# Conv A taken tile by tile with its layer norm between the convolutions, and half of the input loads moved behind the first MLP

## The chip, the cores and the metric

The kernel runs on all 8 cores of one Trainium2 chip. Each core takes one prompt of the batch (2048 positions) and 16 of the 128 sample rows, with the same weights; no core talks to another. The metric is the device time of one execution in microseconds (us), that of the slowest core. PE is the engine of the matmuls, ACT the one of the activations, DVE the one of the element-wise operations, POOL and SP are the engines that issue the transfers (DMAs) of weights and of activations.

## The reference, cut to what matters

Two layers, each with a mixer, an MLP and a gated per-layer input (all rows of the prompt, and one position of each sample):

```
n = rms_norm(h, g_mix);  z = n @ w_in
a_v, a_g, u_b, c_b, c_c, c_x = split(z)          # 384, 384, 256, 384, 384, 384 wide
glu   = a_v * sigmoid(a_g)
ya    = causal_depthwise_conv(glu, conv_a_w) + conv_a_b      # 31 taps
out_a = silu(layer_norm(ya, ln_a_g, ln_a_b))
out_b = (trailing means of u_b - u_b) @ pool_w * pool_scale
out_c = c_b * causal_depthwise_conv(c_c * c_x, conv_c_w)     # 3 taps
h = h + concat(out_a, out_b, out_c) @ w_out
h = h + square(relu(rms_norm(h, g_mlp) @ w_up)) @ w_down
h = h + sigmoid(rms_norm(h, g_ple) @ w_ple_gate) * (p[i] @ w_ple_proj)
```

After the second layer comes a last RMS norm. The last rows of glu, u_b and c_c * c_x are outputs too.

## The kernel before

**Layout and order of work.** The residual H lives in on-chip memory for the whole run, in float32, channels on partitions (8 chunks of 128) and positions along the row. The 2048 positions are four tiles of 512; the 16 samples are a fifth, narrow tile. Work goes in four segments, written (layer, half): (0,0), (0,1), (1,0), (1,1). A first half has tiles 0 and 1, a second half tiles 2, 3 and the sample tile. Each segment runs p1 (the mixer), p2 (the MLP) and p3 (the per-layer input); while p3 ends, the RMS norm of the next segment's tiles is put between its last products.

**Queues.** The order is written by hand: `T.op` emits an instruction on its engine at the place where it is called, and puts waits for the buffers' last writers and readers ahead of it; `T.dma` does so on the queue of SP or POOL. A helper takes the eight accumulator banks (`pb`) in turn. The line of most instructions is that of a helper: L371 is any product with a weight tile, L459 the sum of squares of an RMS norm, L471 and L480 its reciprocal and scaling, L862 the down projection. Weights come through POOL into eight slots (`WS`), as early as a slot comes free.

**Shared memory.** One region, `R`, is the MLP's hidden activation (`HID`) during p2, and everything else at other times: the mixer's buffers, the staging for input tiles (`XST`, two of 2 MB each), for the samples (`XSS`), for the per-layer input (`PS`, one) and for the samples' states (`SST`, one). A buffer of the region waits for whatever overlapped it.

**The prologue** loads parameters, then the four tiles of `xp` through the two `XST` buffers (L433 transposes them into H, ACT and DVE copy them in turn), then the samples, and then runs the first RMS norm.

**p1** first transposes the per-layer input (`p_transposes`, L504; its two tiles share `PS`, so the second load is issued when the first has been transposed). In a second half it then loads and transposes the samples' states (`sample_state_prep`), seven loads one after the other through `SST`. Then come the products for the GLU (`a_proj`, three channel chunks j), the products for u_b and the trailing means on DVE, and the convolution of part A. That is 31 matmuls of 128x512 for each chunk and tile (L678), with a diagonal matrix of weights for each tap. `build_diag` writes the 31 diagonals of a chunk in one DVE instruction (L512) into one of two buffers, `DIAG`. Chunks 0 and 1 stand ready ahead of the segment, chunk 2 is built when chunk 0 has been convolved for both tiles. ACT reads the bank twice (L682, L684), for the values and their squares. After pool_w's products (L699) comes `c_proj(0)`, three products for each tile and a chain on ACT and DVE (L726 to L738). Then the layer norm of all tiles: the sums over channels as matmuls (L770 in float32, L778), a chain over DVE and ACT (L783 to L803), the samples as the last tile. Then `c_proj(1)`, `c_proj(2)` and the output projection.

Of the kernel before, what the change touches and what calls it, by code (L numbers as in the profile page):

```python
# [8 lines left out]
ALU = mybir.AluOpType  # L9
AF = mybir.ActivationFunctionType  # L10
# [8 lines left out]
DA, DB, DC = 384, 256, 384  # L19
# [4 lines left out]
EPS = 1e-6  # L24
# [4 lines left out]
R_CAB, R_LNG, R_LNB, R_PSC, R_CCW = 7, 9, 11, 13, 15  # L29
# [120 lines left out]
class Builder:  # L150
# [225 lines left out]
    def prologue(self):  # L376
        nc, T = self.nc, self.T
# [30 lines left out]
        for c in range(8):  # L408
            bk, bb = self.bank()
# [10 lines left out]
        for l in range(DEPTH):  # L420
            for g in range(4):
                i, h = g // 2, g % 2
                T.dma("pool", [], [self.PWb], self.PW[h * 64:(h + 1) * 64, l, i, h * 64:(h + 1) * 64], self.plw[l, g])
        for t in range(4):
            st, stb = self.XST[t % 2], self.XSTb[t % 2]
            T.dma("sp", [], [stb], st[:], self.xp[t * 512:(t + 1) * 512, :].rearrange("(s p) d -> p s d", p=128))
            for c in range(8):
                bk, bb = self.bank()

                def emit(c=c, bk=bk, st=st):  # L430
                    last = None
                    for s in range(4):
                        last = nc.tensor.transpose(bk[:, s * 128:(s + 1) * 128], st[:, s, c * 128:(c + 1) * 128], self.IDF[:])  # L433
                    return last
                T.op("pe", [stb, self.IDFb], [bb], emit)
                if c % 2 == 0:
                    T.op("act", [bb], [self.Hb[c][t]], lambda c=c, t=t, bk=bk: nc.scalar.copy(
                        self.H[:, c, t * 512:(t + 1) * 512], bk[:]))
                else:
                    T.op("dve", [bb], [self.Hb[c][t]], lambda c=c, t=t, bk=bk: nc.vector.tensor_copy(  # L440
                        self.H[:, c, t * 512:(t + 1) * 512], bk[:]))
        T.dma("sp", [], [self.XSSb], self.XSS[:], self.xs)
        for c in range(8):
            bk, bb = self.bank()
# [139 lines left out]
    def p1(self, l, seg, post_tile):  # L584
# [31 lines left out]
        if seg == 0:  # L616
            for j in range(3):
                T.op("dve", [self.GPb[j][1]], [self.GCb], lambda j=j: nc.vector.tensor_copy(
                    self.GC[:, j, :], self.GBS[:, j, 1024:1054]))
        for i in range(2):  # L620
            if seg == 0:
                T.op("dve", [], [self.USb], lambda: nc.vector.memset(self.US[:, 0:15], 0.0))
# [40 lines left out]
            if stile is not None:  # L663
# [2 lines left out]
                T.op("dve", [self.SMTb, self.STUb, self.INVb], [self.PLSb], lambda i=i: nc.vector.scalar_tensor_tensor(  # L666
                    self.PLS[:, i, :], self.SMT[:, 1, :], self.INVW[:, i:i + 1], self.STU[:, i, 15:31],
                    op0=ALU.mult, op1=ALU.subtract))
        for j in range(3):
            ds = j % 2  # L670
            for t in ptiles:
                bk, bb = self.bank()
                rb = [self.GPb[j][0], self.GPXb[j]] if t.li == 0 else [self.GPb[j][0], self.GPb[j][1]]

                def emit(bk=bk, j=j, t=t, ds=ds):
                    last = None
                    for k in range(31):
                        last = nc.tensor.matmul(bk[:], self.DIAG[ds][:, k, :], self.GBS[:, j, t.lo + k:t.lo + k + 512],  # L678
                                                start=(k == 0), stop=(k == 30))
                    return last  # L680
                T.op("pe", [self.DIAGb[ds]] + rb, [bb], emit)
                T.op("act", [bb, self.PARAMb], [self.YAb[t.li]], lambda bk=bk, j=j, t=t: nc.scalar.activation(  # L682
                    self.YA[t.li][:, j, :], bk[:], AF.Identity, bias=self.prow(j, R_CAB + l)))
                T.op("act", [bb, self.PARAMb], [self.YSb[t.li]], lambda bk=bk, j=j, t=t: nc.scalar.activation(  # L684
                    self.YS[t.li][:, j, :], bk[:], AF.Square, bias=self.prow(j, R_CAB + l)))
            if j == 0:
                self.build_diag(l, 2, 0)
            if stile is not None:
                T.op("dve", [self.STAb, self.CAWTb, self.YASb], [self.YASb], lambda j=j: nc.vector.scalar_tensor_tensor(
                    self.YAS[:, j, :], self.STA[:, j, 30:46], self.CAWT[:, l, j, 30:31], self.YAS[:, j, :],  # L690
                    op0=ALU.mult, op1=ALU.add))
# [1 line left out]
                    self.YAS[:, j, :], self.YAS[:, j, :], self.prow(j, R_CAB + l), None, op0=ALU.add))  # L693
                T.op("dve", [self.YASb], [self.YSSb], lambda j=j: nc.vector.tensor_tensor(
                    self.YSS[:, j, :], self.YAS[:, j, :], self.YAS[:, j, :], op=ALU.mult))
        for i in range(2):
            for t in ptiles:
                bk, bb = self.bank()
# [4 lines left out]
            if stile is not None:  # L703
                t = stile
# [51 lines left out]
                T.op("dve", [self.VSb], [self.STVb], lambda j=j: nc.vector.tensor_copy(self.STV[:, j, 0:2], self.VS[:, 1024:1026]))  # L756

        c_proj(0)
        for t in tiles:
            w = t.w  # L760
            if t.samp:
                ya, yab, ysq, ysb = self.YAS, self.YASb, self.YSS, self.YSSb
            else:
                ya, yab, ysq, ysb = self.YA[t.li], self.YAb[t.li], self.YS[t.li], self.YSb[t.li]
            bs, bsb = self.bank()

            def emit_s(bs=bs, ya=ya, w=w):
                last = None
                for j in range(3):
                    last = nc.tensor.matmul(bs[:, 0:w], self.ONF[:], ya[:, j, 0:w], start=(j == 0), stop=(j == 2))  # L770
                return last
            T.op("pe", [yab, self.ONb], [bsb], emit_s)
            bq, bqb = self.bank()

            def emit_q(bq=bq, ysq=ysq, w=w):
                last = None
                for j in range(3):
                    last = nc.tensor.matmul(bq[:, 0:w], self.ONB[:], ysq[:, j, 0:w], start=(j == 0), stop=(j == 2))  # L778
                return last
            T.op("pe", [ysb, self.ONb], [bqb], emit_q)  # L780
            mean, meanb = self.ring("rs")
            rstd, rstdb = self.ring("rs")
            T.op("dve", [bsb], [meanb], lambda bs=bs, mean=mean, w=w: nc.vector.tensor_scalar(  # L783
                mean[:, 0:w], bs[:, 0:w], 1.0 / DA, None, op0=ALU.mult))
            T.op("dve", [meanb], [rstdb], lambda mean=mean, rstd=rstd, w=w: nc.vector.scalar_tensor_tensor(
                rstd[:, 0:w], mean[:, 0:w], -1.0, mean[:, 0:w], op0=ALU.mult, op1=ALU.mult))
            T.op("dve", [bqb, rstdb], [rstdb], lambda bq=bq, rstd=rstd, w=w: nc.vector.scalar_tensor_tensor(
                rstd[:, 0:w], bq[:, 0:w], 1.0 / DA, rstd[:, 0:w], op0=ALU.mult, op1=ALU.add))
            T.op("dve", [rstdb], [rstdb], lambda rstd=rstd, w=w: nc.vector.tensor_scalar(
                rstd[:, 0:w], rstd[:, 0:w], EPS, None, op0=ALU.add))  # L790
            T.op("act", [rstdb], [rstdb], lambda rstd=rstd, w=w: nc.scalar.activation(rstd[:, 0:w], rstd[:, 0:w], AF.Sqrt))
            T.op("dve", [rstdb], [rstdb], lambda rstd=rstd, w=w: nc.vector.reciprocal(rstd[:, 0:w], rstd[:, 0:w]))
            T.op("dve", [yab, meanb], [yab], lambda ya=ya, mean=mean, w=w: nc.vector.tensor_tensor(
                ya[:, :, 0:w], ya[:, :, 0:w], mean[:, 0:w].unsqueeze(1).broadcast_to([128, 3, w]), op=ALU.subtract))
            T.op("dve", [yab, rstdb], [yab], lambda ya=ya, rstd=rstd, w=w: nc.vector.tensor_tensor(
                ya[:, :, 0:w], ya[:, :, 0:w], rstd[:, 0:w].unsqueeze(1).broadcast_to([128, 3, w]), op=ALU.mult))
            for j in range(3):
                sig, sigb = self.ring("sig")
                T.op("act", [yab, self.PARAMb], [sigb], lambda ya=ya, sig=sig, j=j, w=w: nc.scalar.activation(  # L799
                    sig[:, 0:w], ya[:, j, 0:w], AF.Sigmoid, bias=self.prow(j, R_LNB + l), scale=self.prow(j, R_LNG + l)))  # L800
                T.op("act", [yab, self.PARAMb], [yab], lambda ya=ya, j=j, w=w: nc.scalar.activation(  # L801
                    ya[:, j, 0:w], ya[:, j, 0:w], AF.Identity, bias=self.prow(j, R_LNB + l), scale=self.prow(j, R_LNG + l)))
                T.op("dve", [yab, sigb], [self.MIXb[j][t.li]], lambda ya=ya, sig=sig, j=j, t=t, w=w: nc.vector.tensor_tensor(  # L803
                    self.MIX[:, j, t.lo:t.lo + w], ya[:, j, 0:w], sig[:, 0:w], op=ALU.mult))
        c_proj(1)
        c_proj(2)
        if seg == 1:
# [109 lines left out]
    def program(self):  # L917
# [88 lines left out]
```

How the kernel before makes its waits and increments, by code:

```python
    def _wait(self, e, evs):  # L73
        best = {}
        kn = self.known[e]
        for (sem, val, src) in evs:
            k = id(sem)
            if kn.get(k, 0) >= val:
                continue
            if k not in best or best[k][1] < val:
                best[k] = (sem, val)
        for k, (sem, val) in best.items():
            self.eng[e].wait_ge(sem, val)
            kn[k] = val
            self.nwait += 1
# [24 lines left out]
    def op(self, e, reads, writes, emit):  # L110
        if self.dry:
            return None
        self._wait(e, self.deps(e, reads, writes))
        ins = emit()
        self.cnt[e] += 1
        self.nins += 1
        ins.then_inc(self.sem[e], 1)
        ev = (self.sem[e], self.cnt[e], e)
        self.record(ev, reads, writes)
        return ev
# [1 line left out]
    def dma(self, q, reads, writes, out, in_, **kw):  # L122
        if self.dry:
            return None
        i = self.dnext[q]
        self.dnext[q] = (i + 1) % len(self.dsem[q])
        slot = self.dsem[q][i]
        evs = self.deps("dma:" + q, reads, writes)
        if slot[1] > 0:
            evs.append((slot[0], slot[1], "dma"))
        self._wait(q, evs)
        slot[1] += 16
        self.eng[q].dma_start(out=out, in_=in_, **kw).then_inc(slot[0], 16)
        ev = (slot[0], slot[1], "dma")
        self.record(ev, reads, writes)
        return ev
```

## Time and profile before

| what | us |
|---|---|
| median of 3 runs, lowest and highest | 2400.27, 2279.73, 2531.09 |
| the profiled execution, its own time | 2282.59 |
| its span (slowest core, from first to last instruction) | 2281.4 |
| spans of the eight cores | 2270.0 to 2281.4 |
| PE busy, DVE busy, ACT busy, POOL busy | 1832.2, 988.6, 595.9, 367.5 |

Busy times are sums over the whole span on the slowest core; a wait costs time only where it lies on the chain of work that ends last. Start times below count from the first instruction of that core.

### The profile page before, as it was taken

Reading aid. Unit: us, or ns where it says so; the run is one execution under the profiler, and the core shown is the slowest. Engines: PE = TensorE matmul, PEld = TensorE weight load, DVE = VectorE, ACT = ScalarE, POOL = GpSimd, SP = SyncE. Lnnn points to the kernel's source line nnn. Section 1 sums busy time; section 2 is a strip of 40 time slices with the busy share of each in tenths; the row PEclk is TensorE's granted clock in tenths of the full one; section 3 lists DMA queues with packets and bytes.
Section 4 is the critical chain, followed back from the end, with each engine's and each line's share of the span. In section 5 each row is a group of like instructions: output and inputs, shape, how many; then the busy total and the mean of one; then the engine's idle time right before and its main releaser. Section 6 shows DMA issues by size and latency. Waiting matters only on the chain.

```text
span 2281.4 us, 28142 instructions; the slowest of 8 cores (2270.0 to 2281.4 us)
## 1 busy us (share of the span) xinstructions
PE 1832.2 (80%) x9462; PEld 855.0 (37%) x9462; DVE 988.6 (43%) x1568; ACT 595.9 (26%) x1108; POOL 367.5 (16%) x434
## 2 busy tenths in 40 slices
PE   0697789998497669998789679998639856999974
PEld 0443334443243334444334234443224322444433
DVE  0464555106544454413654554315654355431165
ACT  0413323103223323201422323202421332330033
POOL 2010112222010112222110112122101011222110
PEclk9799889999698789999989789999858977999986
DMA  5442558686331447685561448675524133875631
GB/s 79 129 38 28 51 50 75 64 77 68 64 37 15 49 37 72 60 74 59 54 65 19 41 44 77 65 74 54 85 72 58 14 34 35 75 75 57 67 35 75
DMA packets 423943, 131.24 MB, mean 58 GB/s; under 512 B 413675, under 2 KB 419605, under 8 KB 423740
## 3 DMA queue, kind: packets, MB, share of 16 engines
q0 software_dynamic: 412864, 103.90, 49.4%
q1 hardware_dynamic: 10940, 25.54, 3.5%
q8 instruction: 80, 1.31, 0.2%
q14 instruction: 59, 0.48, 0.1%
HBM read 224.57 MB, written 10.65 MB: 103 GB/s over the span
## 4 chain that ended last, share of the span: by engine, by line
PE 68%; DVE 15%; ACT 7%; issue 5%; DMA 5%; POOL 0%; DVEq 0%; ACTq 0%; SPq 0%; POOLq 0%
PE pb L371 38%; PE pb L862 19%; PE pb L678 7%; DVE N L480 5%; DVE RS L471 3%; ACT SQ L457 2%; DMA R<-xp 1%; ACT R L799 1%; DVE H L475 1%; PE pb L907 1%; DMA R<-pp 1%; PE pb L459 1%; ACT R L801 1%; DVE RS L462 1%; DMA R<-sca 1%
## 5 line engine op out<-in xcount | busy, mean ns | idle before, releaser
L371 PE MATMUL pb<-N,WS 128*128 128x512 bf16 (+1 forms) x4560 | 874.8, 350 | 122.7 <-DVE RS L783 57.5
L371 PEld LDWEIGHTS pb<-N,WS 128*128 128x128 bf16 x4560 | 391.9, 100 | 592.5 <-issue 193.1
L862 PE MATMUL pb<-R,WS 128*128 128x512 bf16 (+1 forms) x2560 | 458.0, 337 | 0.3
L862 PEld LDWEIGHTS pb<-R,WS 128*128 128x128 bf16 x2560 | 214.4, 98 | 242.1 <-issue 1.7
L457 ACT ACTIVATE SQ<-H 128x512 bf16<-128x512 f32 (+1 forms) x280 | 133.1, 537 | 587.8 <-PE pb L459 284.8
L866 DVE TENSOR_TENSOR H<-H,pb 128x512 f32<-128x512 f32 (+1 forms) x80 | 46.7, 584 | 384.2 <-PE pb L862 382.8
L459 PE MATMUL pb<-SQ,ONB 128*128 128x512 bf16 (+1 forms) x280 | 91.6, 355 | 128.3 <-ACT SQ L457 110.1
L133 POOL DMA_DIRECT2D WS<-w_up x128 | 111.9, 874 | 473.0 <-PE pb L371 471.3
L133 POOL DMA_DIRECT2D WS<-w_down x128 | 112.1, 889 | 354.8 <-PE pb L862 268.8
L844 DVE TENSOR_TENSOR R<-RL 128x512 bf16<-128x512 f32 (+1 forms) x160 | 91.0, 587 | 167.4 <-ACT RL L843 167.4
L678 PE MATMUL pb<-R,DIAG 128*128 128x512 bf16 x744 | 161.6, 379 | 0.0
L133 POOL DMA_DIRECT2D WS<-w_in x68 | 59.7, 885 | 572.7 <-PE pb L371 571.8
L849 ACT ACTIVATE R<-RL 128x512 bf16<-128x512 f32 (+1 forms) x160 | 83.7, 543 | 226.4 <-DVE RL L847 226.4
L480 DVE SCALAR_TENSOR_TENSOR N<-H,PARAM,RS 128x512 bf16<-128x512 f32 (+1 forms) x240 | 136.9, 643 | 3.1
L371 PE MATMUL pb<-R,WS 128*128 128x512 bf16 (+1 forms) x640 | 123.0, 351 | 7.9 <-DVE R L738 6.6
L847 DVE TENSOR_SCALAR RL<-pb 128x512 f32<-128x512 f32 (+1 forms) x160 | 90.7, 586 | 84.8 <-PE pb L371 84.2
L471 DVE RECIPROCAL RS<-RS 128x512 f32<-128x512 f32 (+1 forms) x35 | 95.6, 2732 | 40.9 <-ACT RS L467 34.7
L678 PEld LDWEIGHTS pb<-R,DIAG 128*128 128x128 bf16 x744 | 72.0, 97 | 88.3
L843 ACT ACTIVATE RL<-pb 128x512 f32<-128x512 f32 (+1 forms) x160 | 79.0, 513 | 93.5 <-PE pb L371 93.1
L459 PEld LDWEIGHTS pb<-SQ,ONB 128*128 128x128 bf16 x280 | 27.6, 98 | 193.2 <-issue 185.2
L371 PEld LDWEIGHTS pb<-R,WS 128*128 128x128 bf16 x640 | 55.1, 101 | 74.5 <-issue 19.7
L814 DVE TENSOR_TENSOR H<-H,pb 128x512 f32<-128x512 f32 (+1 forms) x80 | 45.1, 583 | 66.2 <-PE pb L371 66.2
(150 smaller groups left out, 1149.2 us busy)
## 6 DMA issues: line engine op xcount, KB each, us to landing
WS<-w_up POOLq DMA_DIRECT2D x128, 256.0 KB, 5.1
WS<-w_down POOLq DMA_DIRECT2D x128, 256.0 KB, 6.8
WS<-w_in POOLq DMA_DIRECT2D x68, 256.0 KB, 5.5
R<-xp SPq DMA_DIRECT2D x4, 2048.0 KB
WS<-w_out POOLq DMA_DIRECT2D x32, 256.0 KB, 6.0
WS<-w_pg POOLq DMA_DIRECT2D x32, 256.0 KB, 5.0
yp<-R SPq DMA_DIRECT2D x4, 2048.0 KB
R<-pp SPq DMA_DIRECT2D x8, 512.0 KB
```

The costliest lines, as they stand in the source:

```text
L133: self.eng[q].dma_start(out=out, in_=in_, **kw).then_inc(slot[0], 16)
L371: last = nc.tensor.matmul(bk[:, 0:w], self.WS[slot][:, k, :], rhs(k), start=(n_ == 0), stop=(n_ == nk - 1))
L457: T.op("act", [self.Hb[c][t.idx]], [sqb], lambda c=c, t=t, sq=sq, w=w: nc.scalar.activation(sq[:, 0:w], self.H[:, c, t.h0:t.h0 + w], AF.Sq ...
L459: T.op("pe", [sqb, self.ONb], [bb], lambda c=c, bk=bk, sq=sq, w=w: nc.tensor.matmul(bk[:, 0:w], self.ONB[:], sq[:, 0:w], start=(c == 0), s ...
L471: T.op("dve", [rb], [rb], lambda r=r, w=w: nc.vector.reciprocal(r[:, 0:w], r[:, 0:w]))
L480: lambda c=c, t=t, r=r, w=w: nc.vector.scalar_tensor_tensor(self.N[:, c, t.lo:t.lo + w], self.H[:, c, t.h0:t.h0 + w], self.prow(c, grow), ...
L678: last = nc.tensor.matmul(bk[:], self.DIAG[ds][:, k, :], self.GBS[:, j, t.lo + k:t.lo + k + 512], start=(k == 0), stop=(k == 30))
L843: T.op("act", [bb], [tmb], lambda: nc.scalar.activation(tm[:, 0:w], bk[:, 0:w], AF.Relu))
L844: T.op("dve", [tmb], [hb], lambda: nc.vector.tensor_tensor(self.HID[:, m, t.lo:t.lo + w], tm[:, 0:w], tm[:, 0:w], op=ALU.mult))
L847: T.op("dve", [bb], [tmb], lambda: nc.vector.tensor_scalar(tm[:, 0:w], bk[:, 0:w], 0.0, None, op0=ALU.max))
L849: T.op("act", [tmb], [hb], lambda: nc.scalar.activation(self.HID[:, m, t.lo:t.lo + w], tm[:, 0:w], AF.Square))
L862: last = nc.tensor.matmul(bk[:, 0:w], self.WS[sl[k // 8]][:, k % 8, :], self.HID[:, k, t.lo:t.lo + w], start=(k == 0), stop=(k == 31))
```

## The change

- `load_x` is split out of the prologue. The prologue calls it for tiles 0 and 1 alone; tiles 2 and 3 and the samples are loaded and transposed between p2 and p3 of segment (0,0), in the same staging buffers.
- `p_transposes` and `sample_state_prep` stand behind `a_proj` (and the copies that follow it), ahead of the products for u_b.
- The six convolutions go tile by tile: chunks 0, 1, 2 of the first tile, then chunks 2, 1, 0 of the second. Chunk 2 is built into buffer 0 after chunk 1 of the first tile is issued, and chunk 0 is built again into buffer 0 for the last convolution. Buffer 1 keeps chunk 1, and both buffers are right for the other half of the same layer, so p2 builds diagonals only where the next segment is of another layer. There are 12 builds in all, as before.
- `layer_norm(t)` is called for the first tile after its third convolution, for the second after its own, and for the samples after that; all three `c_proj` follow. The mean is now scaled by ACT (it was DVE). The small DVE operations on the samples' convolution move behind the second tile's layer norm.

```diff
             for g in range(4):
...
-        for t in range(4):
+        self.load_x(range(2))
+
+    def load_x(self, trange, sample=False):
+        nc, T = self.nc, self.T
+        for t in trange:
             st, stb = self.XST[t % 2], self.XSTb[t % 2]
...
+        if not sample:
+            return
         T.dma("sp", [], [self.XSSb], self.XSS[:], self.xs)
...
         stile = tiles[2] if seg == 1 else None
-        self.p_transposes(l, seg, tiles)
-        if stile is not None:
-            self.sample_state_prep(l)
         for j in range(3):
...
                     self.GC[:, j, :], self.GBS[:, j, 1024:1054]))
+        self.p_transposes(l, seg, tiles)
+        if stile is not None:
+            self.sample_state_prep(l)
         for i in range(2):
...
-        for j in range(3):
-            ds = j % 2
-            for t in ptiles:
...
-            if j == 0:
-                self.build_diag(l, 2, 0)
-            if stile is not None:
...
+        def conv(j, t, ds):
+            bk, bb = self.bank()
...
+        def layer_norm(t):
...
+            T.op("act", [bsb], [meanb], lambda: nc.scalar.activation(mean[:, 0:w], bs[:, 0:w], AF.Copy, scale=1.0 / DA))
...
+        tA, tB = ptiles
+        conv(0, tA, 0)
+        conv(1, tA, 1)
+        self.build_diag(l, 2, 0)
+        conv(2, tA, 0)
+        layer_norm(tA)
+        conv(2, tB, 0)
+        conv(1, tB, 1)
+        self.build_diag(l, 0, 0)
+        conv(0, tB, 0)
+        layer_norm(tB)
+        if stile is not None:
+            for j in range(3):
                 T.op("dve", [self.STAb, self.CAWTb, self.YASb], [self.YASb], lambda j=j: nc.vector.scalar_tensor_tensor(
...
+            layer_norm(stile)
...
         c_proj(0)
-        for t in tiles:
...
-            T.op("dve", [bsb], [meanb], lambda bs=bs, mean=mean, w=w: nc.vector.tensor_scalar(
-                mean[:, 0:w], bs[:, 0:w], 1.0 / DA, None, op0=ALU.mult))
...
         c_proj(1)
...
-            if nxt is not None:
+            if nxt is not None and nxt[0] != l:
...
+            if n == 0:
+                self.load_x(range(2, 4), sample=True)
             self.p3(l, seg, post_tile=after_p3)
```

## Rows read from the trace of the kernel before

**Rows 1.** Windows by stage: stretch, length, busy us (instructions) of each engine, PEclk, DMA.

```profile
139.70:180.00 40.30, 40.30 (x188) 18.11 (x187) 17.57 (x28) 7.50 (x12) 0.88 (x1) 1.00 0.14 13
180.00:249.00 69.00, 46.26 (x175) 19.02 (x173) 39.59 (x48) 27.01 (x36) 7.86 (x9) 0.83 0.36 35
694.60:777.60 83.00, 48.52 (x258) 22.08 (x257) 45.02 (x74) 33.59 (x53) 7.87 (x9) 0.79 0.23 22
```

**Rows 2.** Timeline of the prologue: start, us, engine, line, operation, count, [idle before, releaser].

```profile
49.58 23.30 SPq L133 DMA_DIRECT2D R<-xp  x4
...
58.97 5.96 PE L433 MATMUL pb<-IDF,R 128*128 128x128 f32 x32 [4.15 <-DMA R<-xp]
...
67.12 5.31 PE L433 MATMUL pb<-IDF,R 128*128 128x128 f32 x32 [2.19 <-DMA R<-xp]
...
72.09 0.59 ACT L437 COPY H<-pb 128x512 f32<-128x512 f32 x1 [0.29 <-PE pb L433]
...
90.75 8.42 ACT L457 ACTIVATE SQ<-H 128x512 bf16<-128x512 f32 x16
...
109.40 30.46 PE L371 MATMUL pb<-N,WS 128*128 128x512 bf16 x128 [2.65 <-DVE N L480]
```

**Rows 3.** Timeline where p2 of segment (0,0) hands over to p3.

```profile
524.29 0.37 SPq L133 DMA_DIRECT2D R<-pp  x1
...
529.57 3.62 PE L371 MATMUL pb<-N,WS 128*128 128x512 bf16 x8
...
540.40 2.52 PE L371 MATMUL pb<-N,WS 128*128 128x512 bf16 x8 [3.81 <-DVE N L480]
```

**Rows 4.** DMA queues from 520 to 545 us: packets, MB, share of 16 engines.

```profile
q0 software_dynamic: 2624, 0.66, 29.9%
```

**Rows 5.** Timeline of PE around p_transposes in segments (0,1), (1,0) and (1,1).

```profile
591.82 1.94 PE L504 MATMUL pb<-IDF,R 128*128 128x128 f32 x8
...
599.35 1.94 PE L504 MATMUL pb<-IDF,R 128*128 128x128 f32 x8 [5.59 <-DMA R<-pp]
...
623.53 8.69 PE L371 MATMUL pb<-N,WS 128*128 128x512 bf16 x32
...
1153.49 1.94 PE L504 MATMUL pb<-IDF,R 128*128 128x128 f32 x8 [10.40 <-DVE N L480]
...
1687.47 1.94 PE L504 MATMUL pb<-IDF,R 128*128 128x128 f32 x8 [3.83 <-DMA R<-pp]
```

**Rows 6.** Timeline of DVE in p1: builds in (0,0) and (0,1), the last sample operation.

```profile
156.17 4.29 DVE L512 TENSOR_TENSOR DIAG<-IDB,CAWT 128x3968 bf16<-128x3968 bf16 x1
...
669.99 4.29 DVE L512 TENSOR_TENSOR DIAG<-IDB,CAWT 128x3968 bf16<-128x3968 bf16 x1
...
676.78 0.17 DVE L694 TENSOR_TENSOR YSS<-YAS 128x16 bf16<-128x16 f32 x1
```

**Rows 7.** Timeline of segment (0,0): the last eviction, the first tile's layer norm.

```profile
180.24 0.69 ACT L682 ACTIVATE R<-pb,PARAM 128x512 f32<-128x512 f32 x1 [5.44 <-PE pb L678]
...
191.15 2.74 PE L770 MATMUL pb<-R,ONF 128*128 128x512 f32 x6
...
194.00 0.69 DVE L783 TENSOR_SCALAR RS<-pb 128x512 f32<-128x512 f32 x1
...
212.63 0.69 DVE L803 TENSOR_TENSOR R<-R 128x512 bf16<-128x512 f32 x1 [1.12 <-ACT R L801]
```

**Rows 8.** Timeline of PE after the layer norm's sums, segment (0,0).

```profile
214.07 5.17 PE L371 MATMUL pb<-N,WS 128*128 128x512 bf16 x16 [5.95 <-DVE RS L783]
...
232.31 9.72 PE L371 MATMUL pb<-N,WS 128*128 128x512 bf16 x32 [13.08 <-ACT R L726]
...
249.43 22.61 PE L371 MATMUL pb<-R,WS 128*128 128x512 bf16 x104 [1.01 <-DVE VC L754]
```

**Rows 9.** Chain that ended last: the up projections of (0,1) and (1,1).

```profile
833.63 119.50 PE pb L371 x768
...
1928.67 119.81 PE pb L371 x768
```

More of the change, by code:

```diff
@@ new lines, in conv, with emit @@
+        def conv(j, t, ds):
+            bk, bb = self.bank()
+            rb = [self.GPb[j][0], self.GPXb[j]] if t.li == 0 else [self.GPb[j][0], self.GPb[j][1]]
+            def emit():
+                last = None
+                for k in range(31):
+                    last = nc.tensor.matmul(bk[:], self.DIAG[ds][:, k, :], self.GBS[:, j, t.lo + k:t.lo + k + 512],
+                                            start=(k == 0), stop=(k == 30))
+                return last
+            T.op("pe", [self.DIAGb[ds]] + rb, [bb], emit)
+            T.op("act", [bb, self.PARAMb], [self.YAb[t.li]], lambda: nc.scalar.activation(
+                self.YA[t.li][:, j, :], bk[:], AF.Identity, bias=self.prow(j, R_CAB + l)))
+            T.op("act", [bb, self.PARAMb], [self.YSb[t.li]], lambda: nc.scalar.activation(
+                self.YS[t.li][:, j, :], bk[:], AF.Square, bias=self.prow(j, R_CAB + l)))
@@ new lines, in layer_norm, with emit_s, emit_q @@
+        def layer_norm(t):
+            w = t.w
+            if t.samp:
+                ya, yab, ysq, ysb = self.YAS, self.YASb, self.YSS, self.YSSb
+            else:
+                ya, yab, ysq, ysb = self.YA[t.li], self.YAb[t.li], self.YS[t.li], self.YSb[t.li]
+            bs, bsb = self.bank()
+            def emit_s():
+                last = None
+                for j in range(3):
+                    last = nc.tensor.matmul(bs[:, 0:w], self.ONF[:], ya[:, j, 0:w], start=(j == 0), stop=(j == 2))
+                return last
+            T.op("pe", [yab, self.ONb], [bsb], emit_s)
+            bq, bqb = self.bank()
+            def emit_q():
+                last = None
+                for j in range(3):
+                    last = nc.tensor.matmul(bq[:, 0:w], self.ONB[:], ysq[:, j, 0:w], start=(j == 0), stop=(j == 2))
+                return last
+            T.op("pe", [ysb, self.ONb], [bqb], emit_q)
+            mean, meanb = self.ring("rs")
+            rstd, rstdb = self.ring("rs")
+            T.op("act", [bsb], [meanb], lambda: nc.scalar.activation(mean[:, 0:w], bs[:, 0:w], AF.Copy, scale=1.0 / DA))
+            T.op("dve", [meanb], [rstdb], lambda: nc.vector.scalar_tensor_tensor(
+                rstd[:, 0:w], mean[:, 0:w], -1.0, mean[:, 0:w], op0=ALU.mult, op1=ALU.mult))
+            T.op("dve", [bqb, rstdb], [rstdb], lambda: nc.vector.scalar_tensor_tensor(
+                rstd[:, 0:w], bq[:, 0:w], 1.0 / DA, rstd[:, 0:w], op0=ALU.mult, op1=ALU.add))
+            T.op("dve", [rstdb], [rstdb], lambda: nc.vector.tensor_scalar(
+                rstd[:, 0:w], rstd[:, 0:w], EPS, None, op0=ALU.add))
+            T.op("act", [rstdb], [rstdb], lambda: nc.scalar.activation(rstd[:, 0:w], rstd[:, 0:w], AF.Sqrt))
+            T.op("dve", [rstdb], [rstdb], lambda: nc.vector.reciprocal(rstd[:, 0:w], rstd[:, 0:w]))
+            T.op("dve", [yab, meanb], [yab], lambda: nc.vector.tensor_tensor(
+                ya[:, :, 0:w], ya[:, :, 0:w], mean[:, 0:w].unsqueeze(1).broadcast_to([128, 3, w]), op=ALU.subtract))
+            T.op("dve", [yab, rstdb], [yab], lambda: nc.vector.tensor_tensor(
+                ya[:, :, 0:w], ya[:, :, 0:w], rstd[:, 0:w].unsqueeze(1).broadcast_to([128, 3, w]), op=ALU.mult))
+            for j in range(3):
+                sig, sigb = self.ring("sig")
+                T.op("act", [yab, self.PARAMb], [sigb], lambda sig=sig, j=j: nc.scalar.activation(
+                    sig[:, 0:w], ya[:, j, 0:w], AF.Sigmoid, bias=self.prow(j, R_LNB + l), scale=self.prow(j, R_LNG + l)))
+                T.op("act", [yab, self.PARAMb], [yab], lambda j=j: nc.scalar.activation(
+                    ya[:, j, 0:w], ya[:, j, 0:w], AF.Identity, bias=self.prow(j, R_LNB + l), scale=self.prow(j, R_LNG + l)))
+                T.op("dve", [yab, sigb], [self.MIXb[j][t.li]], lambda sig=sig, j=j: nc.vector.tensor_tensor(
+                    self.MIX[:, j, t.lo:t.lo + w], ya[:, j, 0:w], sig[:, 0:w], op=ALU.mult))
@@ L689, in p1 @@
+        tA, tB = ptiles
[10 more added lines that the diff above has]
+        if stile is not None:
+            for j in range(3):
                 T.op("dve", [self.STAb, self.CAWTb, self.YASb], [self.YASb], lambda j=j: nc.vector.scalar_tensor_tensor(
@@ L758, in p1 @@
         c_proj(0)
-        for t in tiles:
[L760 to L782, printed above, removed]
-            T.op("dve", [bsb], [meanb], lambda bs=bs, mean=mean, w=w: nc.vector.tensor_scalar(
-                mean[:, 0:w], bs[:, 0:w], 1.0 / DA, None, op0=ALU.mult))
[L785 to L804, printed above, removed]
```

13 lines of the change are left out of this document (removed).

## The prediction

> **What bounds the kernel now.** I read the chain of waits first: two thirds of the span are matmuls, so most of the time is TensorE's own work, and a change of order can only gain or lose in the gaps. Then I read the windows by stage [rows 1]. In segment (0,0) the six convolutions are one block, 40.3 us with PE full and the granted clock at 1.00. From there to the output projection the stage is 69.0 us long and PE is busy for 46.3. In (0,1), which has the samples too, that stage is 83.0 us with 48.5 busy. So each segment loses 23 to 35 us to PE's waits around the layer norm, and that is the time that the change is after. Outside p1, PE waits for the input loads of the prologue [rows 2] and for the chain of small loads ahead of p1 in a second half [rows 5].
>
> How to read what follows: each engine executes its own instructions in the order in which they are written, and waits at the first one whose data is missing. I therefore rewrite each engine's list in the new order and carry durations over from the rows.
>
> **A. Prologue: -18 us.** Tile 1 is in H when ACT's last copy ends, at 72.09 + 0.59 = 72.7; the first square of the RMS norm starts at 90.75, after tiles 2, 3 and the samples [rows 2]. The change lets it start at 72.7, and the first product of a_proj moves with it from 109.40 to about 91.4. That is 18.0.
>
> **B. The same loads ahead of p3: +16 us (10 to 19).** The staging buffers overlap the hidden activation, so SP can't issue the two loads until the last down projection is done. The first load of the region after it is issued at 524.29 now [rows 3]. In the prologue the first tile lands 58.97 - 49.58 = 9.4 us after its issue, the next one 8.15 us later [rows 2]. Four weight loads are in flight at this point, and the software queue took 29.9% of 25 us, 7.5 us, of all transfer engines [rows 4]. If none of that delays the tiles, tile 3 lands at 524.3 + 9.4 + 8.15 = 541.8; if all of it does, at 549. I take 546, nearer to the full delay, since the engines are shared. Its 32 transposes take 5.3 us [rows 2] and those of the samples 1 us, all ahead of p3 in PE's list: p3 starts at about 552. Now it starts at 529.57, has done its first 20 products by 536.6 and goes on at 540.40, after a wait for the norm of tile 1 [rows 3]. That wait covers part of the loads. At 552 the norm is long done and the 20 products take 4.4 to 5 us, so the loss is 552 + 4.7 - 540.4 = 16. SP's list has nothing else that this delays: the next load behind is the per-layer input of (0,1), not wanted before 591.82 [rows 5].
>
> The tiles of 2 MB move at 2.1 MB in 8.15 us, 257 GB/s, with eight cores loading at once [rows 2]. The Trainium skill (DMA: Bandwidth & Descriptors, Anatomy of one DMA) fits a transfer of the software path by some 2 us plus its bytes at 436 GB/s. By that tile 3 would land 6 us earlier, B would be about +10 and the total 6 us lower; the trace doesn't agree with that rate here.
>
> **C. The per-layer input behind a_proj: +14 us in all.** What is moved is a stretch in which PE is in series with small loads. Second halves: in (0,1) the stretch is 591.82 to 623.53, 31.7 us, nearly all waits for one load after another [rows 5]. Each load is issued when the transposes of the one before are done, and these stand in PE's list, now behind a_proj. So the whole stretch moves and does not shrink: 0, plus a second start of PE at the lower clock, +2 (0 to 3). In (1,1) PE also waited 3.83 us for the first of these loads [rows 5], and a_proj now covers that: -1.8 with the second start. First halves: the two transposes were hidden behind the RMS norm in (0,0). Now PE transposes one tile (about 1.5), waits for the second load (5.59 in (0,1); two weight loads fly with it: 4 to 8) and transposes again (1.9), then starts cold: +10.5 (6 to 14). In (1,0) the same costs 10.5, but there PE sat idle for 10.40 us in this place [rows 5], which a_proj's 32 products of the first tile (6.9) can now use: +3.5 (0 to 9). Sum: 2 - 1.8 + 10.5 + 3.5 = 14.2.
>
> **D. Convolutions and layer norm: +42 us in all.** Here is the core of the change. T counts from the first convolution; one convolution is 40.3 / 6 = 6.7 us [rows 1].
>
> First half, (0,0). Two convolutions end at T = 13.4. The third needs chunk 2's diagonals. Their build stands in DVE's list behind the trailing means, which are unchanged, and DVE reaches it at 156.17, T = 16.5, done at T = 20.8 [rows 6]. Before, PE needed it only at T = 26.8. **Wait 7.4.** After each wait of some length products run at the lower clock for a while: 16 products took 5.17 us after 5.95 of idleness, 32 took 9.72 after 13.08 [rows 8], where 0.217 each is the later pace (22.61 / 104): 1.7 and 2.8, say 2.3 for each wait. So the third ends at 29.8. The norm's sums wait 1.2 for ACT's eviction [rows 7], and take 2.6 + 0.65: T = 34.2. From the end of the mean (194.69) to the last multiply (213.32) the chain of DVE and ACT is 18.6 us long [rows 7]; moving the mean to ACT swaps 0.7 for 0.6. It ends at T = 53.2. Only then does DVE come to the second build, 4.3 more: 57.6. PE had two convolutions to cover this, until 47.6. **Wait 10.0**, and 2.3. The last convolution ends at 66.6, the second tile's sums at 71.0, its chain at 89.9. In its shadow PE does pool_w's products and four of the 18 products of c_proj (79). The fifth's bank still holds a pool_w product that ACT evicts only after the chain, at 90.1. **Wait 11.1**, and 2.3. The other 14 products at 24 x 0.217 / 3 = 1.74 each end at 116.7, and the last chain of c_proj costs 1.1: the output projection starts at T = 117.8. Before: 249.0 - 139.7, less the 1.7 of a product already done, 107.6. **+10.** The layer norm of the first tile is indeed hidden, some 17 us saved; the two builds give it back with interest.
>
> Second half, (0,1). The build ends at 674.28, T = 19.9 [rows 6], 6.5 of wait; all goes as above to the second tile's sums at 70.1 and its chain at 89.0. But the samples' sums stand next in PE's list, and the nine DVE operations that feed them stand behind that chain: they take from 674.28 to 676.95, 2.7 us [rows 6]. **PE waits 21.6** with nothing of c_proj in the shadow, and then has 1.2 of pool_w, 33.9 of c_proj with samples, 2.3 and a last chain of 4.4: T = 134.2. Before: 40.2 of convolutions, which began at 654.4, and 83.0 to the output projection, 123.2 [rows 1]. **+11.** The samples' own norm ends before a bank is wanted.
>
> Layer 1 has the same lists: 2 x (10 + 11) = 42. Each segment may be 4 off either way, and all four together: 26 to 58.
>
> **E. Builds in p2: 0.** Two segments lose their builds between the up projections. These cost nothing: 119.50 us with them in (0,1), 119.81 without in (1,1) [rows 9].
>
> **Sum.** -18 + 16 + 14 + 42 = +54, on the profiled execution's 2282.59: 2336. That execution stands at the low end of the three runs (2279.73 to 2531.09, median 2400.27), and I forecast for one like it. A change of 2%, 46 us, is about what can be told from none.
>
> **Rivals.** (1) *Not slower: DVE has the diagonals ready.* If both builds are done when PE arrives, each segment loses two waits and two cold starts, 22 us, and with the rest as above D becomes about -44: a total of 2250, faster by 1.4%. It decides where the first tile's chain and the build together are shorter than two convolutions, 18.6 + 4.3 against 13.4, and where the trailing means end by T = 9 instead of 16.5. Nothing in the rows shortens either; chance 0.05. (2) *Shorter stalls.* The waits stand but TensorE's clock doesn't fall in them, as PE has worked without a gap before; twelve cold starts are spared (28 us), or a part of them and some of B: 2290 to 2318, within 2%. Against it: 32 products were slow after 13.08 us of idleness following a full block [rows 8]. Chance 0.2. (3) *More of the same:* the transfers of B and C meet more weight loads than I allow, and c_proj, all of it now behind the norm, is held up by banks once more: at the upper bounds B +19, C +22, D +58, a total of 2364. Chance 0.13. That the change doesn't do what it says is no separate case: the lists are rewritten as it says, and the first norm does get hidden.
>
> **How the numbers follow.** The forecast, 2318 to 2356, has 0.62. The range 2298 to 2364 leaves out rival 1, the lowest part of 2 and the highest of 3. Slower by over 2% means above 2328: four fifths of the forecast and all of rival 3, 0.63. Faster by over 2%, below 2237, needs rival 1 and more: 0.04. The rest, 0.33, is within 2%.
>
> **What would show it.** In the profile of the changed kernel the first a_proj product starts near 91 us. p3 of (0,0) starts some 20 us later after p2 than now, with PE waiting for a load of xp. p_transposes has the same gaps, behind a_proj. In each p1 the convolutions are no block any more: PE has one gap of 7 us before the third and one of 10 before the sixth, both released by L512, and in second halves a third of 20 us released by the samples' DVE operations. If the convolutions show no gap for L512, D is wrong and rival 1 holds. If the gaps are there and the stage lengths are equal to those of before, then c_proj runs faster behind the norm than I let it.

## The result, and the profile after

The kernel after takes **2337.76 us** (median of 9 runs), the kernel before 2281.64 (10 runs beside it): the ratio is 1.0246 [1.0235, 1.0258], slower by some 56 us. The three times shown ahead had a disturbed run as their median; ratios here leave such runs out. So the forecast of 2336 must be read against the 2282.59 that its sum was made against, where it means +54; beside the shown median of 2400.27 the bare number would look like a fall.

The slowest core spans 2336.7 us (core 3; 2281.4 before, core 4), and the mean over the cores goes from 2276.8 to 2331.5, +54.7. The timeline of PE in the kernel after (start, us, engine, line, operation, count, [idle before, releaser]) answers to [rows 2, 3, 5, 7, 8]:

```profile
92.21 8.44 PE L371 MATMUL pb<-N,WS 128*128 128x512 bf16 x32 [9.70 <-DVE N L486]
...
121.99 1.94 PE L510 MATMUL pb<-IDF,R 128*128 128x128 f32 x8 [5.73 <-DMA R<-pp]
...
131.64 13.57 PE L682 MATMUL pb<-R,DIAG 128*128 128x512 bf16 x62
152.66 8.73 PE L682 MATMUL pb<-R,DIAG 128*128 128x512 bf16 x31 [7.45 <-DVE DIAG L518]
162.37 2.81 PE L702 MATMUL pb<-R,ONF 128*128 128x512 f32 x6 [0.98 <-ACT R L686]
...
165.67 13.57 PE L682 MATMUL pb<-R,DIAG 128*128 128x512 bf16 x62
189.08 9.28 PE L682 MATMUL pb<-R,DIAG 128*128 128x512 bf16 x31 [9.84 <-DVE DIAG L518]
...
221.35 25.99 PE L371 MATMUL pb<-N,WS 128*128 128x512 bf16 x112 [10.77 <-ACT R L763]
...
249.95 10.30 PE L371 MATMUL pb<-R,WS 128*128 128x512 bf16 x47 [0.88 <-DVE VC L816]
...
536.58 6.41 PE L437 MATMUL pb<-IDF,R 128*128 128x128 f32 x32 [6.11 <-DMA R<-xp]
546.01 5.13 PE L437 MATMUL pb<-IDF,R 128*128 128x128 f32 x32 [3.02 <-DMA R<-xp]
...
552.32 1.89 PE L371 MATMUL pb<-N,WS 128*128 128x512 bf16 x8
...
690.59 9.40 PE L682 MATMUL pb<-R,DIAG 128*128 128x512 bf16 x31 [6.56 <-DVE DIAG L518]
...
727.42 9.76 PE L682 MATMUL pb<-R,DIAG 128*128 128x512 bf16 x31 [9.57 <-DVE DIAG L518]
...
762.81 1.43 PE L702 MATMUL pb<-YAS,ONF 128*128 128x16 f32 x6 [21.18 <-DVE YAS L753]
...
772.64 29.59 PE L371 MATMUL pb<-N,WS 128*128 128x512 bf16 x200 [2.37 <-ACT R L763]
...
1186.60 15.99 PE L371 MATMUL pb<-N,WS 128*128 128x512 bf16 x64 [5.09 <-DVE RL L897]
```

a_proj starts 17.2 us earlier than before (109.40). The convolutions fall into a pair, a wait of 7.45 and a third, a pair, a wait of 9.84 and a sixth; both waits are released by the build, which is now L518. The second pair follows the norm's sums without a gap: the first tile's layer norm is hidden. Then c_proj waits 10.77 us for a bank; in (0,1) the samples' sums wait 21.18 and c_proj 2.37. p3 starts at 552.32 (529.57 before), behind two tiles. The chain of waits (start, us, what) tells why the builds are late:

```profile
146.48 0.76 DVE R L661
...
148.11 4.30 DVE DIAG L518
152.66 8.74 PE pb L682 x31
...
162.37 2.83 PE pb L702 x6
...
170.12 3.35 DVE RS L723
...
183.13 0.82 ACT R L732
184.66 4.29 DVE DIAG L518
189.08 9.30 PE pb L682 x31
...
220.54 0.68 ACT R L763
221.35 27.73 PE pb L371 x120
...
300.90 110.04 PE pb L371 x496
```

Read it downwards: the first build (148.11) starts when the trailing means (L661) leave DVE, the second (184.66) when the first tile's norm does, 19.5 us after that norm's float32 sums ended (162.37 + 2.83 = 165.20). Each holds PE, and the chain goes through PE, DVE and ACT in turn instead of staying on PE. The windows of the stage (stretch, length, busy us of PE, PEld, DVE, ACT, POOL, then granted clock, DMA share, GB/s) answer to [rows 1]:

```profile
131.60:202.60 71.00, 51.74 (x205) 21.63 (x204) 32.37 (x37) 17.55 (x25) 0.88 (x1) 0.88 0.07 7
202.60:249.00 46.40, 35.63 (x157) 15.49 (x155) 27.32 (x37) 18.14 (x26) 7.87 (x9) 0.89 0.44 40
740.80:806.90 66.10, 39.23 (x244) 19.07 (x243) 35.43 (x72) 25.47 (x44) 7.88 (x9) 0.83 0.31 30
```

Before, 40.30 us of convolutions ran with PE full at a clock of 1.00. Now the convolutions with both norm sums take 71.00, PE is busy for 51.74 of it, and the clock is 0.88. The rest of the stage is shorter than before (46.40 where [rows 1] have 69.00), but not by as much.

Where the time went, between the same marks in the PE timelines of four cores (2, 3, 4 and 7; mean, us):

| part | forecast | measured | marks |
|---|---|---|---|
| A | -18 | -18.9 | start to the end of the first RMS sums: 99.3 to 80.4 |
| B | +16 | +11.5 | output projection of (0,0) to the RMS sums ahead of (0,1): 342.3 to 353.85 |
| C | +14.2 | +17.7 | RMS sums to first convolution: +10.3, +1.3, +5.9, +0.1 in the order of the segments |
| D | +42 | +44.4 | first convolution to output projection: 109.8, 123.15, 109.5, 122.85 become 118.4, 136.0, 118.65, 136.5 |
| sum | +54 | +54.7 | |

### The profile page after: what moved, and what is told of

It reads as the page before. It is cut to its first block, busy times and chain, and to the rows that moved or that the text cites. A ratio compares the mean times of both kernels' runs of the same rounds, so it can differ in the third digit from the quotient of the medians.

```text
span 2336.7 us, 28135 instructions; the slowest of 8 cores (2326.7 to 2336.7 us)
## 1 busy us (share of the span) xinstructions
PE 1844.9 (79%) x9462; PEld 855.8 (37%) x9462; DVE 984.7 (42%) x1558; ACT 602.3 (26%) x1118; POOL 367.7 (16%) x434
## 4 chain that ended last, share of the span: by engine, by line
PE 65%; DVE 17%; ACT 7%; DMA 5%; issue 5%; POOL 0%; DVEq 0%; ACTq 0%; SPq 0%; POOLq 0%
PE pb L371 39%; PE pb L878 19%; DVE N L486 4%; DVE RS L477 3%; PE pb L682 3%; DVE DIAG L518 2%; DMA R<-xp 2%; ACT SQ L463 2%; PE pb L702 1%; PE pb L465 1%; ACT R L730 1%; DVE R L661 1%; DVE H L481 1%; DMA R<-pp 1%; PE pb L923 1%
## 5 line engine op out<-in xcount | busy, mean ns | idle before, releaser
L682 PE MATMUL pb<-R,DIAG 128*128 128x512 bf16 x744 | 182.9, 410 | 66.9 <-DVE DIAG L518 66.9
```

## The experiments

The theory is that of the prediction: four independent parts with the signs of the table, and D lost because each engine takes its list in order and the builds and the samples' operations stand behind a norm chain. The rivals are those of the prediction, and later others about what would repair it. "Post" below is the stretch of D, from the first convolution to the output projection, in the four segments, read on the cores of the profiled execution; before, it is 109.8 / 123.2 / 109.5 / 122.9.

**One part at a time.** The first kernel has the new convolution and norm order alone, with both load edits undone:

```diff
-        self.load_x(range(2))
+        self.load_x(range(4), sample=True)
...
+        self.p_transposes(l, seg, tiles)   # back at the head of p1
```

> Only the new order of convolutions, builds and layer norms (parts D and E); prologue loads and p_transposes stand as before. Theory (the waits for the two builds and for the samples' operations cost more than the hidden norm saves): the four stretches from the first convolution to the output projection grow by 8.6, 13.2, 9.2 and 13.5 us as in the changed kernel, +44.5 in all, so about 2326 against 2281.6. Rival (the new order is a gain or neutral by itself, and the loss of the whole change comes from the moved loads, whose waits disturb the segments): 2282 or less.

Measured: 2324.71, ratio 1.018 [1.0167, 1.0194]. PE waits as in the kernel after, here on core 7:

```profile
164.24 8.34 PE L682 MATMUL pb<-R,DIAG 128*128 128x512 bf16 x31 [7.45 <-DVE DIAG L518]
...
200.01 9.21 PE L682 MATMUL pb<-R,DIAG 128*128 128x512 bf16 x31 [9.58 <-DVE DIAG L518]
...
232.21 25.96 PE L371 MATMUL pb<-N,WS 128*128 128x512 bf16 x112 [10.77 <-ACT R L763]
```

D needs neither of the other parts. The second kernel is before with A and B alone (`load_x(range(2))` in the prologue, `load_x(range(2, 4), sample=True)` ahead of p3):

> Only the input loads of tiles 2, 3 and the samples moved behind the first MLP (parts A and B). Theory: -17.2 in the prologue, +14.0 between p2 and p3 of (0,0), so about -3: 2278. Rival (the second term was small only because the conv part had changed the state of the queues, or the loads are hidden when the rest is as before): -10 or better, 2271.

Measured: 2278.0, 0.9973 [0.9964, 0.9983]: the prologue's gain outweighs B by 6 us, where -18 + 16 would leave 2. B is +11.8 on core 2 (342.4 to 354.2). The third is before with C alone, `p_transposes` and the samples' states moved behind a_proj:

> Only p_transposes and sample_state_prep moved behind a_proj (part C). Theory: +9.1, +1.5, +4.2, -2.7 in the four segments, about +12: 2294. The stretch of small loads in second halves keeps its 31 us. Rival (a_proj covers the loads, as they can be issued while it runs): the stretch shrinks by the length of a_proj, some 24 us in each second half, and the kernel is faster, 2240.

Measured: 1.0092 [1.0077, 1.0107], +21 us. The stretches of C grow by 16.5 (mean of four cores), as in the kernel after (17.7). On all eight cores the profiled execution is 22 us longer in the mean: C grows by 18.5, and the prologue by 2.0 and the stretch with p3 of (0,0) by 1.2, which this edit does not touch. Part of the 21 can also be the slowest core: core 0 waited 31.5 us in all for the second load of the per-layer input, other cores 24.1 to 26.8, as in its timeline:

```profile
641.41 1.94 PE L504 MATMUL pb<-IDF,R 128*128 128x128 f32 x8 [9.39 <-DMA R<-pp]
```

The rival, that a_proj covers the loads of the second halves, falls: their stretches did not shrink. The three together, 41 - 6 + 21 = 56, make the change's 56.

**D without the late build.** A third buffer for the diagonals, laid over scratch that is idle in p1, takes the build out of the convolutions, and four of the twelve builds with it; the order stays.

```diff
+        self.DIAG.append(self.X[:, 0:31 * 128]...)   # X holds RL and SQ as well
...
+        self.build_diag(l, 2, 2)      # behind a_proj
-        self.build_diag(l, 2, 0)
-        conv(2, tA, 0)
+        conv(2, tA, 2)
...
-        conv(2, tB, 0)
+        conv(2, tB, 2)
         conv(1, tB, 1)
-        self.build_diag(l, 0, 0)
```

> The changed kernel with a third buffer of diagonals, in the memory that the MLP's and the norms' scratch tiles use at other times. Chunk 2 is built right behind a_proj, and nothing is built between the convolutions. Theory (PE waits for the two builds alone): the gaps of 7.4 and 9.8 us and the slow start behind each of them (2.0 and 2.6 us) vanish in every segment, 4 x 22 = 87 us: 2250, below the kernel before. Rival (the builds only stand where PE would wait anyway, for the eviction of the convolutions by ACT behind the first tile's norm, or the second tile's norm then takes it back): less than half of it, 2295 or more.

Measured: 2252.37, 0.9864 [0.9849, 0.9879], some 31 us less than before. Post 97.2 / 114.5 / 97.3 / 114.9. PE on core 0:

```profile
133.04 13.57 PE L686 MATMUL pb<-R,DIAG 128*128 128x512 bf16 x62
146.46 6.87 PE L686 MATMUL pb<-R,X 128*128 128x512 bf16 x31
...
164.31 13.57 PE L686 MATMUL pb<-R,DIAG 128*128 128x512 bf16 x62
...
200.90 27.16 PE L374 MATMUL pb<-N,WS 128*128 128x512 bf16 x112 [10.77 <-ACT R L765]
```

No convolution waits, and 31 products take 6.87 us where they took 8.73 to 9.76 behind the waits. The waits for builds came to 66.9 us in the kernel after, and their slow starts to about 19 (eight times 2.4, the mean of the four shown less 6.87): 86, and the four posts lost 85.6. So the build in DVE's list is the cause of D's loss, shown by its removal, and rival 1's 2250 is what the change would have been with the diagonals ready.

**D without the samples' wait.** On the kernel after, the samples' nine DVE operations go behind chunk 2's build and their norm behind the second build:

```diff
         self.build_diag(l, 2, 0)
+        if stile is not None: ...     # YAS and YSS, all three chunks
...
         self.build_diag(l, 0, 0)
+        if stile is not None:
+            layer_norm(stile)
         conv(0, tB, 0)
```

> The changed kernel with one thing moved: the samples' nine small DVE operations stand behind chunk 2's build, and the samples' norm behind the second build, ahead of the last convolution. Theory (in second halves PE waits 21.2 us for these operations only because they stand behind the second tile's norm in DVE's list): that wait goes, the wait for a bank that first halves have comes in its place, and each second half gains about 11 us: 2337 - 22 = 2315. Rival (the wait is that of the second tile's norm, which blocks c_proj anyway): 2330 or more.

Measured: 2317.76, 1.0151 [1.0125, 1.0178], 20 us less than the kernel after. Post of the second halves 125.7 and 124.9 (mean of the eight cores). On core 7:

```profile
764.36 31.53 PE L371 MATMUL pb<-N,WS 128*128 128x512 bf16 x200 [14.17 <-ACT R L764]
```

Of the 21.18 us about half is gained; the rest is now waited for at the bank, which ACT frees only behind the second tile's chain. That is what the prediction feared of c_proj and had in first halves alone.

**More work into the shadow.** Three diagonals, early samples, and pool_w's products ahead of the last convolution, so that ACT evicts them before the chain:

```diff
+        for i in range(2): ...        # pool_w, moved up
         conv(0, tB, 0)
         layer_norm(tB)
```

> Three buffers of diagonals as in the run e4_three_diag, the samples' operations and norm early, and pool_w's products ahead of the last convolution, so that ACT evicts them before the second tile's norm and all eight banks are free for c_proj. Theory: the wait for a bank in c_proj (10.8 us in first halves) falls to about 5, then c_proj's own chain on ACT and DVE, 4.2 us a tile, sets the end; first halves gain 4, second halves 15 over e4_three_diag: 2252 - 38 = 2214. Rival (c_proj's chain already sets the end in e4_three_diag, so an earlier start of its products gains nothing): 2245 or more.

Measured: 0.9807 [0.9774, 0.984], about 2239, between the theory and the rival. Post 96 / 108.4 / 97 / 108.5: first halves gain 1 us where 4 were expected, second halves 6 where 15 were. Core 3:

```profile
183.61 2.81 PE L706 MATMUL pb<-R,ONF 128*128 128x512 f32 x6 [2.58 <-ACT R L690]
...
205.51 19.11 PE L374 MATMUL pb<-N,WS 128*128 128x512 bf16 x80 [4.62 <-ACT R L790]
227.06 1.89 PE L374 MATMUL pb<-R,WS 128*128 128x512 bf16 x8 [2.44 <-DVE R L802]
230.98 22.61 PE L374 MATMUL pb<-R,WS 128*128 128x512 bf16 x104 [2.03 <-DVE VC L818]
```

The bank wait fell from 10.77 to 4.62, but the second tile's sums wait 2.58 for ACT, busy with pool_w, and the output projection now waits 2.44 and 2.03 for the last chain of c_proj, which DVE ends later than PE. To test that last point I left two of conv C's three taps out of that chain:

```diff
-                    T.op("dve", ..., scalar_tensor_tensor(tm[:], V[:, 1:513], w1, tm[:], ...))
-                    T.op("dve", ..., scalar_tensor_tensor(tm[:], V[:, 0:512], w0, tm[:], ...))
```

> The run e6_norm_in_shadow with two of the three taps of conv C left out (two DVE operations of 0.75 us for each tile in c_proj's chain, so out_c is another value). Theory (in e6 the gain that was missing is held by c_proj's chain on ACT and DVE, six tiles at 4.2 us behind the second norm): with a chain of some 2.5 us a tile PE sets the end, the two waits of 2.4 and 2.0 us at the output projection's start and part of the banks' waits go, 4.5 to 5 us in each segment: 2239 - 19 = 2220. Rival (PE and its slow start set the end, and the missing gain lies in the later sums): 2235 or more.

Measured: 0.9734 [0.9691, 0.9778], 17 us less. Post 91 / 106.1 / 90.5 / 106.2, and on core 3 one block without a wait ahead of the output projection:

```profile
225.14 24.34 PE L374 MATMUL pb<-R,WS 128*128 128x512 bf16 x112
```

The same cut on the kernel with three diagonals alone:

> The same two taps left out of the run e4_three_diag. Theory (there PE sets the end behind its wait for a bank, 14 products of c_proj, and the chain is just as long, so that either alone gains little): 0.9 us in first halves and some 3 in second halves, 2252 - 8 = 2244. Rival (the chain sets the end there already): 1.7 us less for each of six tiles, 10 a segment, 2212.

Measured: 0.9829 [0.9771, 0.9886], an interval too wide to tell by; the posts do: 94.5 / 112.6 / 94.3 / 112.7. First halves gain 2.7 and 3.0 us, where 0.9 was expected and where the same cut gave 5 and 6.5 behind the short bank wait. Second halves gain 1.9 and 2.2 here and 2.3 there. So in first halves DVE's chain counts for more once the bank wait is short; in second halves the two don't differ.

**B with a cover.** Before with A, and the transposes of the two tiles between products of p3:

```diff
+            mid = {3: (lambda: self.load_x(range(2, 3))),
+                   5: (lambda: self.load_x(range(3, 4), sample=True))}
...
+            if mid is not None and t.li == 0 and m in mid:
+                mid[m]()
             bg_, bgb = self.mm(sl[0], t)
```

> The kernel before with the loads of tiles 2, 3 and the samples behind the first MLP (parts A and B), but their transposes between the products of p3 instead of ahead of them. Theory (part B is PE's wait for the loads, some 9 us, plus 11 us of transposes, less what the norm of tile 1 covered): the wait goes and the transposes stay: 2283 - 17 + 10 = 2275, some 3 us better than the run e2_load_only. Rival (part B is the transfers' load on the queues, wherever the transposes stand): 2278 or more, no better than e2_load_only.

Measured: 2273.48, 0.9952 [0.9924, 0.9979], which doesn't separate theory and rival. The trace tells more, core 1:

```profile
535.58 3.66 PE L437 MATMUL pb<-IDF,R 128*128 128x128 f32 x32
...
547.71 3.66 PE L437 MATMUL pb<-IDF,R 128*128 128x128 f32 x32
```

The transposes wait for nothing and take 3.66 us each, where the kernel after needs 6.41 and 5.13. B is 350.7 and 351.0 on cores 1 and 5, where A and B alone left 352.1 and 355.7, and before had 342.4 on both. So 3 us are regained, and of the 8.5 that stay 7.3 are the two groups of transposes themselves. PE's wait is gone as the theory has it; that the transfers still cost something is not excluded.

**All repairs.** The kernel with three diagonals, early samples and early pool_w gets that load, and the per-layer input and the samples' states come into buffers of their own during the p3 before:

```diff
+            if n > 0 and nxt is not None:
+                self.pre_load(*nxt)       # per-layer input and states of the next segment
             self.p3(l, seg, post_tile=after_p3, mid=mid)
...
+        if seg == 0:
+            self.p_transposes(l, seg, tiles)   # head of p1; behind a_proj with samples
```

> As e6_norm_in_shadow, with the moved loads mended too: the transposes of tiles 2, 3 and the samples stand between the products of p3, where their loads have long landed; the per-layer input and the samples' states of a segment have a buffer each and are all loaded during the p3 before; a first half transposes its per-layer input at the top of p1 again, a second half behind a_proj. Theory: part C falls from +17 to about 0, the second halves' 31 us of waits for one load after another shrink to some 10 us of transposes (-44), and part B falls by about 9: 2214 - 70 = 2144. Rival (the many loads during p3 hold up its weights, or the transposes are then bound by DVE's reads of their banks): 2180 or more.

Measured: **2190.66, 0.9586 [0.9566, 0.9606]**, the fastest kernel here; 50 us from the one with the norm in the shadow, not 70. The stretches of C fell to 39.6 / 47.6 / 44.2 / 47.3, some 16.5 in each second half where 22 were expected. That is half of what is missing. The other half is B: it was to fall by 9, and is 356.5 in the mean of the cores beside 353.8 with the norm in the shadow. Core 3 behind a_proj of (0,1):

```profile
602.42 1.94 PE L536 MATMUL pb<-IDF,R 128*128 128x128 f32 x16
...
607.96 0.29 PE L554 MATMUL pb<-IDF,R 120*128 120x120 f32 x1 [1.60 <-DVE TMPS L556]
```

Core 7 in p3 of (0,0):

```profile
525.03 1.89 PE L381 MATMUL pb<-N,WS 128*128 128x512 bf16 x8 [1.71 <-DMA WS<-w_pg]
...
534.53 1.89 PE L381 MATMUL pb<-N,WS 128*128 128x512 bf16 x8 [2.92 <-DMA WS<-w_pg]
```

No transpose of C waits for a load any more; PE now waits for DVE to read the banks of the state transposes. But in p3 of (0,0) it waits on every core for p3's own weights, 1.0 to 6.6 us in all: loads of w_pg land 14 to 21 us after their issue there (medians of the cores), where the run e8_load_in_p3 has 5.2 to 6.5. So both halves of the rival held in part: the loads gathered in this stretch hold up its weights, and the state transposes are bound by DVE's reads.

Last, the same kernel with pool_w back behind the norms:

```diff
-        for i in range(2): ...        # pool_w, ahead of conv(0, tB, 0)
...
+        for i in range(2): ...        # behind the layer norms
```

> The run e7_all_repairs with pool_w's products back behind the norms. Theory (ahead of the last convolution they cost a second half 4.4 + 0.6 us of waits for banks and a slow start, and make ACT's evictions late by 1.6 us for the second tile's sums in every segment, about what they give back): second halves gain some 4 us each, first halves lose 1 to 2: 2190 - 5 = 2185. Rival (the free banks are worth more than that): 2195 or more.

Measured: 2200.69 and 2202.76, two times and no interval (profiled span 2199.6 beside 2189.8), but the theory's 2185 falls. Core 3:

```profile
677.88 5.46 PE L731 MATMUL pb<-R,ONF 128*128 128x512 f32 x6 [7.69 <-ACT R L715]
...
702.52 32.26 PE L381 MATMUL pb<-N,WS 128*128 128x512 bf16 x200 [13.75 <-ACT R L791]
```

The bank wait is back at 13.75, and second halves take 113 to 115 us instead of 108.5; first halves take 96.7 in both kernels. So banks freed early are worth more than ACT's delay in second halves, and the two come out even in first halves.

## Why the prediction came out as it did

**Where it failed: the base of the sum, and three of its terms.** 2336 is 54 us above the execution that it counts from (2282.59), but 64 below the median shown ahead (2400.27). Read beside that median it announces a gain, and the kernel lost 56 us (2281.64 to 2337.76). "I forecast for one like it" says so in words alone; a difference or a ratio would have said it in the number. Read from 2282.59, direction and size held, and what failed are terms: B, +16, measured +11.5; C, +14.2, measured +17.7; D, +42, measured +44.4. That they add up to +54.7 beside +54 is luck in part, since the errors (-4.5, +3.5, +2.4, and -0.9 in A) cancel.

**What bounds it.** Held: the gaps around the norm were the place of both loss and gain. The kernel with three diagonals won 86 us there over the change, and the change lost 44.

**A** held: -18.9 beside -18; the square of the RMS norm starts when the second tile is in H.

**B, the term most off:** +11.5 beside +16. On the slowest core the forecast start of p3, about 552, was met (552.32), and so was the last tile (546.01 beside 546). The step that failed is the last, "the loss is 552 + 4.7 - 540.4 = 16"; two things were missing from it. After its wait of 3.81 us [rows 3] p3 of before made a slow start too: from 540.40 to the next RMS sums at 569.12 it needed 28.72 us, the kernel after 583.68 - 556.64 = 27.04 for the same products, 1.7 less. So from slowest core to slowest core B is 14.1 (342.3 to 356.4). And 546, 21.7 us behind the issue at 524.3, is the slowest core's tile: on the four cores of the table the transposes of the last tile start 18.9, 21.1, 15.5 and 20.5 us after the loads' issue, 19.0 in the mean, 2.7 sooner. 16 - 1.7 - 2.7 = 11.6. On core 4:

```profile
530.21 6.23 PE L437 MATMUL pb<-IDF,R 128*128 128x128 f32 x32 [3.04 <-DMA R<-xp]
537.07 0.63 PE L437 MATMUL pb<-IDF,R 128*128 128x128 f32 x4 [0.62 <-DMA R<-xp]
```

The Trainium skill's rate (DMA: Bandwidth & Descriptors, Anatomy of one DMA), from which the prediction estimated B at about +10, comes nearer to this sum than +16, but not by its rate: 2.1 MB took 537.07 - 530.21 = 6.9 us on core 4, 306 GB/s, and 9.4 us on core 3, not 436 GB/s on either. The page's fit is of the software path, and the profile books these loads under `hardware_dynamic`.

**C:** +17.7 beside +14.2. (0,0) was right (+10.3 beside +10.5), (0,1) nearly (+1.3 beside +2). In (1,0) the step that lets a_proj's 32 products of the first tile use the idle 10.40 us [rows 5] was too kind, +5.9 instead of +3.5. The products run early as forecast (PE is at them from 1172.76), but the gain was counted from core 4, where PE idled longest: on cores 2, 3 and 7 the wait was 9.75, 9.04 and 8.19 us, and the stretch before was 43.0 to 43.8 there beside core 4's 45.8. On core 4 alone it grew by 4.5, and its second load was waited for 7.31 us, where 5.59 was taken. The 5.09 us in the row at 1186.60 is no loss of its own. The bank that the profile names (L897) comes free at 1186.43, but the second tile's norm, which these products need, ends no earlier than 1186.35; on core 3:

```profile
1180.96 5.39 DVE L486 SCALAR_TENSOR_TENSOR N<-H,PARAM,RS 128x512 bf16<-128x512 f32 x8
1186.27 0.16 DVE L897 TENSOR_TENSOR RL<-pb,RL 128x16 f32<-128x16 f32 x1
```

In (1,1) the gain of 1.8 did not come (+0.1).

**D** held in its mechanism and nearly in size, +44.4 beside +42. In (0,0) the waits were forecast as 7.4, 10.0 and 11.1 and came as 7.45, 9.84 and 10.77; in (0,1) 6.5, about 10 and 21.6 came as 6.56, 9.57 and 21.18. The slow starts behind builds, taken as 2.3, were 1.9 to 2.9. That single waits came so close fits a change of nothing but order: durations carried over, and the lists of DVE and PE could be run forward by hand. First halves lost 8.6 and 9.2, not 10; second halves 12.9 and 13.7, not 11. A sentence of the prediction failed there, "The samples' own norm ends before a bank is wanted": in (0,1) ACT ends that norm at 771.93 and only then evicts pool_w's products (L763), so that c_proj waits 2.37 us for a bank (the row at 772.64).

**E** held: in (0,0), one of the two segments that lose their builds, the up projections take 110.04 us (the row at 300.90), and 110.07 with the builds before; (0,1) and (1,1) of [rows 9] have in both kernels the same builds, two and none.

**The rivals.** (1) did not come about, for the reason that the rows gave, and the experiment with three diagonals shows its price to be right: 2252 beside 2250. (2) fell: 31 products took 8.73 to 9.76 us behind every wait, 6.87 without. (3) fell for B, held in a small way for C (+17.7 of its +22), and in c_proj for the 2.37 us of second halves.

## What to carry to other kernels

When work is interleaved to hide a chain on one engine, write out the list of every engine in the new order and run it forward: here a build of 4.3 us, harmless in the old place, stood behind a chain of 19 us and gave back more than the hidden norm saved, while a spare buffer turned the same order into a gain. Follow the banks and buffers of the work put into a shadow as closely as its data, since a product waits for an eviction that is queued behind the very chain it should cover. A load that is moved needs its consumers placed between other products as well, or PE waits for it in the new place; and many loads moved into one stretch hold up the weights that this stretch needs.

## What the runs showed that was not expected

- The cores of one execution do not wait alike for the same loads: ahead of p3 PE's two waits for xp were 3.04 + 0.62 us on core 4 and 6.11 + 3.02 on core 3. An estimate of a load or of an idle stretch that is read on one core holds for that core.
- A load of 2.1 MB with weight loads in flight landed 11.7 us after its issue at 524.88 on core 3 and the next 9.4 later, but on core 4 8.6 us after its issue at 521.58 and the next 6.9 later; the prologue's took 9.4 and 8.15 on core 4 of before [rows 2]. What sets the difference was not tested.
- Six float32 products of the norm's sums took 5.46 us after 7.69 of idleness, 2.81 otherwise: a wait ahead of a short float32 step nearly doubled it.
